# Constant matmuls in TensorE's waits: the norms, the attention heads and the router of a two-layer hybrid encoder

## The chip, the cores and the metric

One core of one Trainium2 chip runs the whole kernel in one launch. The metric is the device time of one execution in microseconds. Engines are named as the profile names them: PE (TensorE, its weight loads apart as PEld), DVE (VectorE), ACT (ScalarE), POOL (GpSimd) and SP (SyncE, which here issues the weight DMAs). "Clock" is the TensorE clock that was granted, 1.00 for 2.4 GHz and 0.50 for 1.2 GHz.

## The reference, cut to what matters

256 tokens of width 1024 go through two layers in float32. Each layer is a token mixer and a channel mixer, each between two norms.

```python
def rmsnorm(u, g):
    r = uf * lax.rsqrt(jnp.mean(uf * uf, axis=-1, keepdims=True) + EPS)
    return (r * g.astype(jnp.float32)).astype(u.dtype)

for l in range(DEPTH):                                   # DEPTH = 2
    shift, scale, gate = ada_modulation(c, w_ada[l, 0], b_ada[l, 0])
    h = rmsnorm(x, g_norm[l, 0]) * (1.0 + scale) + shift
    y = hybrid_mixer(h, ...)                             # one input projection, three groups, one output projection
    x = x + gate * rmsnorm(y, g_norm[l, 1])
    shift, scale, gate = ada_modulation(c, w_ada[l, 1], b_ada[l, 1])
    h = rmsnorm(x, g_norm[l, 2]) * (1.0 + scale) + shift
    if l % 2 == 0: y = swiglu(h, ...)                    # dense, width 3584
    else:          y = moe_swiglu(h, ...)                # top 2 of 8 experts, each of width 3584
    x = x + gate * rmsnorm(y, g_norm[l, 3])
```

The mixer's three groups are differential attention (4 heads; each subtracts one softmax from another), an mLSTM in matrix form (6 heads) and latent attention (6 heads, keys and values from a low-rank projection, a rotary part). The router of the last channel mixer is a product of h with eight columns, from which the two largest are taken per token.

## The kernel before, in words

Activations lie transposed: `xT` and `hT` hold the 1024 features as 8 tiles of 128 partitions by 256 tokens. Each engine has one program in the order in which it is written; semaphores join them. PE has eight PSUM banks: two (`PG`), four (`Y`) and two (`TRB`, called `tr`), which take turns in a ring whose order is the list `tr_names()`: each use of a `tr` bank has a name, and `take_tr(name)` (L779) makes PE wait until the use before it in the same bank, two names earlier in the list, has been read out. Weights of the mixers and the dense layer stream in one order through seven slots of 1 MB (`ring`); SP issues the next load when PE has read the slot's last user.

The pieces that the change touches, in the order of PE's program:

- `stats(kind, n, q)` (L785), the sums of a norm, seven times: "pre" 0 before mixer 0, "post" 0 behind it, "pre" 1, the dense layer, "post" 1, "pre" 2 before mixer 1, "post" 2, "pre" 3. PE adds up squares that ACT has written (L793, bank "partial"), DVE copies the sums out, PE turns them into columns (L798, bank "total"), DVE scales, POOL takes the root (L2287), DVE builds a diagonal (L1761), and PE lays it over all partitions (L803, bank "laid", the bank that "partial" had). DVE copies that out as `rsb` and multiplies. PE waits for the diagonal with `diag_ready`.
- `ada_rows` (L817) and `ada_columns` (L828) make shift, scale and gate from c. They stand between a "post" and a "pre" norm in some places and among the mixer's pieces in others. None stands between "post" 2 and "pre" 3.
- `at(h)` (L924) transposes the weights of differential head h, from DVE's combined scores (`combined`, L1837). at(0) and at(1) come before the projection of the mLSTM's output gate, at(2) and at(3) after it and after `ada_columns`. Directly after at(3) come the score units 0 to 3 of the latent heads, `c_unit(u)` (L914 the product of 96 rows, L916 a mask of one row).
- Then "ao" (L1041), the product of the transposed weights with the values, 24 products of 64 columns; then the projection of the mLSTM's values (L885); then `pt(u)` (L934), which transposes the exponentials of latent unit u, in the order pt(0), c_unit(4), pt(1), c_unit(5), pt(2) to pt(5), and an `ada_rows`. The ring's order there is at2, at3, ao, pt0, pt1: pt1 has the bank of "ao", which DVE empties when it scales the differential heads' output (L1942), after the mLSTM's values (L1933), a sum (L1936) and a root on POOL (L2283).
- Later in the mixer: the mLSTM's weights (L1069 to L1077, per head), its outputs (L1090, L1104) and the output projection (L1130).
- After "pre" 3: the router (L1183), whose products wait one by one for `h_ready` (ACT's shift of h), 16 transposes of h (L1187), the logits (L1193), and from there DVE's choice of experts.

`ident` is the 128 by 128 identity and `con[:, C_IOTA:C_IOTA + T]` 256 columns of running numbers, both loaded once at the start.

Of the kernel before, what the change touches and what calls it, by code (L numbers as in the profile page):

```python
# [25 lines left out]
T, D, L = 256, 1024, 2  # L26
# [27 lines left out]
C_ID, C_TRI, C_CAUS, C_MU, C_MK, C_IOTA, C_ROT, C_FREQ, C_SEL, C_END = 0, 128, 256, 384, 512, 640, 1152, 1184, 1185, 1193  # L54
# [192 lines left out]
def build(nc, ap, out, ypairs):  # L247
# [13 lines left out]
    with ExitStack() as ctx:  # L261
# [35 lines left out]
        con = sb("con", [P, C_END])  # L297
# [151 lines left out]
        ident = con[:, C_ID:C_ID + P]  # L449
# [236 lines left out]
        def sc_done(kind, i, l):  # L686
            name = ((kind, i), l)
            return sc_free[SC.bank(name)], SC.before(name) + 1
# [75 lines left out]
        def _(pe):  # L764
            mm = nc.tensor.matmul
# [13 lines left out]
            def take_tr(name):  # L779
                b = TR.bank(name)  # L780
                if TR.before(name):
                    pe.wait_ge(tr_free[b], TR.before(name))
                return tr[b]

            def stats(kind, n, q):  # L785


                bank = take_tr((kind, n, "partial"))
                for k in range(KD):
                    if k % 2 == 0:  # L790
                        pe.wait_ge(sq_ready, 4 * q + k // 2 + 1)
                    g = 32 * (k % 4)
                    last = mm(bank[g:g + 32, 0:T], ones[:, 0:32], scr[:, k, :], start=(k < 4), stop=(k >= 4))  # L793
                last.then_inc(tr_full, 1)
                bank = take_tr((kind, n, "total"))
                pe.wait_ge(*tr_done(kind, n, "partial"))
                for b in range(TB):
                    last = mm(bank[:, b:b + 1], s4[:, b * P:(b + 1) * P], ones[:, 0:1], start=True, stop=True)  # L798
                last.then_inc(tr_full, 1)
                bank = take_tr((kind, n, "laid"))  # L800
                pe.wait_ge(diag_ready, q + 1)
                for b in range(TB):
                    last = mm(bank[:, b * P:(b + 1) * P], ones[:, :], diag[:, b, :], start=True, stop=True)  # L803
                last.then_inc(tr_full, 1)
# [63 lines left out]
            def mixer(l):  # L868
# [50 lines left out]

                def at(h):  # L920
                    bank = take_tr((f"at{h}", l))
                    pe.wait_ge(combined, AH * l + h + 1)
                    for i in range(3):
                        last = nc.tensor.transpose(bank[:, i * P:(i + 1) * P], aA[:, h % 2, i * P:(i + 1) * P], ident)  # L924
                    last.then_inc(tr_full, 1)

                def pt(u):
                    p, b = u // 2, u % 2
                    bank = take_tr((f"pt{u}", l))
                    pe.wait_ge(*sc_done("c", u, l))  # L930
                    for j in range(2):
                        for kb in range(b + 1):
                            i = j * (b + 1) + kb
                            last = nc.tensor.transpose(bank[:, i * P:(i + 1) * P],  # L934
                                                       E[:, u % 4, j * T + kb * P:j * T + (kb + 1) * P], ident)
                    last.then_inc(tr_full, 1)
# [4 lines left out]
                for b in range(TB):  # L941
                    bank = take_pj((f"lat{b}", l))
# [5 lines left out]
                bank = take_pj(("va", l))  # L948
# [6 lines left out]
                bank = take_tr(("lx", l))  # L955
# [7 lines left out]
                bank = take_tr(("lz", l))  # L963
# [4 lines left out]
                bank = take_tr(("lf", l))  # L968
# [13 lines left out]
                for p in range(3):  # L982
                    bank = take_pj((f"uq{p}", l))
                    for j in range(2):
# [3 lines left out]
                                  start=False, stop=True)  # L988
                    last.then_inc(pj_full, 1)
                for p in range(3):  # L990
                    bank = take_pj((f"uk{p}", l))
# [5 lines left out]
                for b in range(TB):  # L997
                    bank = take_pj((f"uv{b}", l))
                    last = mm(bank[:, 0:CH * CV].rearrange("p (h c) -> p h c", h=CH), ckT[:, b * P:(b + 1) * P], wv,
                              start=True, stop=True)  # L1000
# [12 lines left out]
                for i in range(4):  # L1013
                    bank = take_sc((("rot", i), l))
                    src = qall[CN:CN + CR, 2 * i:2 * i + 2, :].rearrange("p h t -> p (h t)") if i < 3 else zT[CN:CN + CR, :]
                    n = 2 * T if i < 3 else T
# [16 lines left out]
                bank = take_tr(("ao", l))  # L1033
# [3 lines left out]
                for b in range(TB):  # L1037
                    for h in range(AH):
                        o = bank[:, (b * AH + h) * AV:(b * AH + h + 1) * AV]
                        for kb in range(b + 1):  # L1040
                            last = mm(o, aT[:, h, (b + kb) * P:(b + kb + 1) * P], va[:, kb, h * AV:(h + 1) * AV],  # L1041
                                      start=(kb == 0), stop=(kb == b))
                last.then_inc(tr_full, 1)
                s0, s1 = slot("in", keys[10]), slot("in", keys[11])
                for b in range(TB):
                    bank = take_pj((f"vb{b}", l))
# [10 lines left out]
                bank = take_tr(("gt", l))  # L1057
# [8 lines left out]
                for h in range(BH):  # L1066
                    bank = take_sc((("w", h), l))
# [6 lines left out]
                    bank = take_sc((("s", h), l))  # L1074
# [3 lines left out]
                       start=True, stop=True).then_inc(sc_full, 1)  # L1078
# [6 lines left out]
                for b in range(TB):  # L1085
                    bank = take_tr((f"co{b}", l))
# [11 lines left out]
                for b in range(TB):  # L1098
                    bank = take_tr((f"bo{b}", l))
# [8 lines left out]
                for i in range(4):  # L1108
                    bank = take_tr((f"mt{i}", l))
# [16 lines left out]
                for c in range(D // SW):  # L1126
                    s = slot("out", c)
                    for j in range(2):
                        for k in range(KD):
                            last = mm(Yk[:, 2 * c + j, :], ring[:, s, k, j * P:(j + 1) * P], mixT[:, k, :],  # L1130
                                      start=(k == 0), stop=(k == KD - 1))
# [11 lines left out]
            for i, (name, m) in enumerate((("param1", 124), ("param2", 112))):  # L1143
                bank = take_tr(name)
                nc.tensor.transpose(bank[:, 0:m], prow[0:m, i, :], ident[0:m, 0:m]).then_inc(tr_full, 1)
            bank = take_tr("lam")
# [30 lines left out]
            stats("post", 2, 5)  # L1177
            stats_pre(3, 6)
            bank = take_tr("router")
            for k in range(KD):  # L1180
                pe.wait_ge(h_ready, 3 * KD + k + 1)
                g = 32 * (k % 4)
                last = mm(bank[g:g + 32, 0:T], wr[:, k, :], hT[:, k, :], start=(k < 4), stop=(k >= 4))  # L1183
# [1197 lines left out]
```

## Time and profile before

| | us |
|---|---|
| median of 3 runs | 1907.81 (1906.05 to 1909.73) |
| profiled execution | 1906.16 |
| its span, first to last instruction | 1904.2 |
| PE busy | 1650.5 (87%) |
| DVE, ACT, POOL busy | 700.8, 535.3, 63.0 |
| mean granted TensorE clock | 0.90 |

Times in the rows below are microseconds from the start of the span. A float32 matmul is recorded as two instructions and its transposes as one. The chain that ended last is the path that set the end: a piece on it, made shorter, moves the end until another path is longer.

### The profile page before, as it was taken

Reading aid. Unit: us, or ns where it says so; the run is one execution under the profiler, and the core shown is the slowest. Engines: PE = TensorE matmul, PEld = TensorE weight load, DVE = VectorE, ACT = ScalarE, POOL = GpSimd, SP = SyncE. Lnnn points to the kernel's source line nnn. Section 1 sums busy time; section 2 is a strip of 40 time slices with the busy share of each in tenths; the row PEclk is TensorE's granted clock in tenths of the full one; section 3 lists DMA queues with packets and bytes.
Section 4 is the critical chain, followed back from the end, with each engine's and each line's share of the span. In section 5 each row is a group of like instructions: output and inputs, shape, how many; then the busy total and the mean of one; then the engine's idle time right before and its main releaser. Section 6 shows DMA issues by size and latency. Waiting matters only on the chain.

```text
span 1904.2 us, 31801 instructions
## 1 busy us (share of the span) xinstructions
PE 1650.5 (87%) x12994; PEld 1241.9 (65%) x12995; DVE 700.8 (37%) x1019; ACT 535.3 (28%) x724; POOL 63.0 (3%) x67
## 2 busy tenths in 40 slices
PE   3899996999998999966666899989998669999895
PEld 1767775999987667745444687547776546666552
DVE  1134216445532242140000786116664115555312
ACT  1132104333321231020000665015552024444101
POOL 0000000000000000000000000000000000000002
PEclk9997688999999877868777899999999879999998
DMA  5733345655525133258999999998566997554694
GB/s 214 273 139 126 133 155 221 247 195 184 192 94 199 34 144 133 89 243 327 419 421 419 421 407 372 395 420 346 233 265 238 401 419 290 199 199 199 262 417 186
DMA packets 76980, 488.89 MB, mean 257 GB/s; under 512 B 12097, under 2 KB 16461, under 8 KB 18957
## 3 DMA queue, kind: packets, MB, share of 16 engines
q1 hardware_dynamic: 71616, 478.02, 62.8%
q10 hardware_dynamic: 4620, 6.41, 1.0%
q8 instruction: 122, 2.00, 0.4%
q0 software_dynamic: 576, 2.10, 0.3%
q14 instruction: 46, 0.37, 0.1%
HBM read 482.56 MB, written 3.93 MB: 255 GB/s over the span
## 4 chain that ended last, share of the span: by engine, by line
PE 77%; DMA 10%; issue 4%; DVE 3%; ACT 2%; ACTq 2%; POOL 1%; SPq 1%; POOLq 0%; DVEq 0%
PE PG L1302 13%; DMA arena<-in_experts 8%; PE PG L1246 7%; PE Y L1352 6%; PE Y L877 4%; PE PG L1291 4%; PE Y L1258 4%; PE TRB L1231 3%; PE Y L885 3%; PE Y L1130 3%; PE PG L841 3%; PE PG L842 3%; PE PG L843 3%; PE TRB L817 3%; PE Y L1341 2%
## 5 line engine op out<-in xcount | busy, mean ns | idle before, releaser
L1420 ACT ACTIVATE arena<-PG 128x256 f32<-128x256 f32 (+2 forms) x169 | 58.2, 344 | 734.7 <-PE PG L1246 355.9
L1246 PE MATMUL PG<-ring,mixT 128*32 128x128 f32 (+1 forms) x1920 | 118.5, 347 | 65.2 <-issue 65.2
L2192 DVE COPY arena<-TRB 128x64 f32<-128x64 f32 (+1 forms) x98 | 24.8, 253 | 359.9 <-PE TRB L1231 359.9
L1246 PEld LDWEIGHTS PG<-ring,mixT 128*32 128x32 f32 (+1 forms) x1920 | 89.2, 136 | 98.2 <-issue 82.6
L1246 PE MATMUL PG<-arena,mixT 128*32 128x128 f32 (+1 forms) x1664 | 103.7, 359 | 41.4 <-issue 41.3
L841 PE MATMUL PG<-h_parts,parts 128*128 128x256 f32 x448 | 128.0, 286 | 10.2 <-DVE parts L2068 10.2
L842 PE MATMUL PG<-h_parts,parts 128*128 128x256 f32 x448 | 127.6, 285 | 0.0
L843 PE MATMUL PG<-h_parts,parts 128*128 128x256 f32 x448 | 127.6, 285 | 0.0
L1246 PEld LDWEIGHTS PG<-arena,mixT 128*32 128x32 f32 (+1 forms) x1664 | 80.3, 142 | 69.8 <-issue 56.5
L1420 ACT ACTIVATE parts<-ring 128x2048 fp32r<-128x2048 f32 x63 | 120.0, 1911 | 13.4 <-PE Y L843 8.3
L2068 DVE TENSOR_TENSOR parts<-ring,parts 128x2048 fp32r<-128x2048 f32 x42 | 95.9, 2291 | 25.7 <-ACT parts L1420 25.6
L841 PEld LDWEIGHTS PG<-h_parts,parts 128*128 128x128 f32 x448 | 86.9, 194 | 10.8 <-DVE parts L2068 10.4
L877 PE MATMUL Y<-hT,ring 128*128 128x256 f32 x416 | 93.6, 385 | 0.0
L1231 PEld LDWEIGHTS TRB<-con,arena 64*128 64x128 f32 (+1 forms) x448 | 64.0, 195 | 42.7 <-issue 34.0
L1231 PE MATMUL TRB<-con,arena 64*128 64x128 f32 (+1 forms) x448 | 87.6, 312 | 4.1 <-DVE arena L2170 4.1
L1302 PE MATMUL PG<-parts,rope_parts 128*128 128x512 f32 x312 | 89.0, 407 | 0.0
L842 PEld LDWEIGHTS PG<-h_parts,parts 128*128 128x128 f32 x448 | 87.0, 194 | 0.0
L843 PEld LDWEIGHTS PG<-h_parts,parts 128*128 128x128 f32 x448 | 86.9, 194 | 0.0
L877 PEld LDWEIGHTS Y<-hT,ring 128*128 128x128 f32 x416 | 79.4, 193 | 11.2
L2170 DVE TENSOR_TENSOR arena<-PG,arena 64x128 f32<-64x128 f32 (+2 forms) x140 | 52.3, 373 | 88.6 <-ACT arena L1420 85.6
L1352 PE MATMUL Y<-h_parts,parts 128*128 128x512 f32 x312 | 81.0, 401 | 0.0
L1352 PEld LDWEIGHTS Y<-h_parts,parts 128*128 128x128 f32 x312 | 56.5, 188 | 27.2 <-issue 15.9
(360 smaller groups left out, 2884.1 us busy)
## 6 DMA issues: line engine op xcount, KB each, us to landing
ring<-in_experts SPq DMA_DIRECT2D x168, 1024.0 KB, 13.7
arena<-in_experts SPq DMA_DIRECT2D x168, 1024.0 KB, 17.1
ring<-in_weights SPq DMA_DIRECT2D x116, 1024.0 KB, 6.0
ring<-in_weights SPq DMA_DIRECT2D x4, 512.0 KB, 4.0
ypairs<-hT ACTq DMA_DIRECT2D x3, 512.0 KB, 7.8
tok<-in_x ACTq DMA_DIRECT2D x1, 1024.0 KB, 13.8
result<-scr SPq DMA_DIRECT2D x2, 512.0 KB, 2.6
ring<-in_weights SPq DMA_DIRECT2D x2, 432.0 KB, 6.1
```

Source lines behind the costliest of these rows:

```text
L841: mm(out_, w_hi[w][:, c], x[0], start=first, stop=False, skip_group_check=True)
L842: mm(out_, w_hi[w][:, c], x[1], start=False, stop=False, skip_group_check=True)
L843: return mm(out_, w_lo[w][:, c], x[0], start=False, stop=last, skip_group_check=True)
L877: last = mm(bank_part, ring[:, s, k, c:c + m], hT[:, k, :], start=(k == 0), stop=(k == KD - 1))
L1231: last = mm(tr[u % 2][:, f * P:(f + 1) * P], actK[r, u % 2, f * P:(f + 1) * P], ident[r, :], start=True, stop=True)
L1246: last = mm(bank[i * n:(i + 1) * n, 0:width], xe[:, k, 0:n], w[k // 4][:, k % 4, i * width:(i + 1) * width], start=(k == 0), stop=(k == KD ...
L1258: last = mm(o, actT[:, s % 2, f, 0:n], w[:, f, c:c + width], start=(s == 0 and f == 0), stop=(s == STAGES - 1 and f == 1))
L1291: last = mm(PG[g * m:(g + 1) * m, i, 0:width], xe[:, h * KD // 2 + k, j * P:j * P + m], w[:, k, g * width:(g + 1) * width], start=(h == 0 ...
L1302: last = mm(bank, x[j][:, h * KD // 2 + k, :], w[:, k, :], start=(opens and k == 0), stop=(closes and k == KD // 2 - 1))
L1352: last = mm(o, a[:, u % 2, f, :], w[:, f, c:c + width], start=(opens and s == 0 and f == 0), stop=(closes and s == STAGES - 1 and f == 1))
L1420: return nc.scalar.activation(out_, in_, func, **kw)
L2068: V.tensor_tensor(w_lo[d % SPLITS], ring[:, slot_of[slot_of_dense(d)], :, :].rearrange("p k c -> p (k c)"), w_hi[d % SPLITS].bitcast(F32), ...
```

## The change

A helper `busy(bank, n)` issues n matmuls of the identity with 256 columns of the constants into a bank that PE has just taken; nothing reads what they write, as the next real matmul into the bank starts anew. It is called in seven kinds of places: three matmuls in each norm between the taking of the "laid" bank and the wait for the diagonal; six more in "pre" 3 between the taking of the "partial" bank and the wait for the squares; four and two in at(2) and at(3), and four in pt(1), between the taking of the bank and the wait for what is transposed; three before the router's products. Nothing else is moved, removed or waited for.

```diff
+            def busy(bank, n):
+
+                for _ in range(n):
+                    mm(bank[:, 0:T], ident, con[:, C_IOTA:C_IOTA + T], start=True, stop=True)
+
             def stats(kind, n, q):
                 bank = take_tr((kind, n, "partial"))
+                if (kind, n) == ("pre", 3):
+                    busy(bank, 6)
                 for k in range(KD):
...
                 bank = take_tr((kind, n, "laid"))
+                busy(bank, 3)
                 pe.wait_ge(diag_ready, q + 1)
...
                 def at(h):
                     bank = take_tr((f"at{h}", l))
+                    if h >= 2:
+                        busy(bank, 4 if h == 2 else 2)
                     pe.wait_ge(combined, AH * l + h + 1)
...
                 def pt(u):
                     p, b = u // 2, u % 2
                     bank = take_tr((f"pt{u}", l))
+                    if u == 1:
+                        busy(bank, 4)
                     pe.wait_ge(*sc_done("c", u, l))
...
             bank = take_tr("router")
+            busy(bank, 3)
             for k in range(KD):
                 pe.wait_ge(h_ready, 3 * KD + k + 1)
```

## Rows read from the trace of the kernel before

**Rows 1.** The page: the chain that ended last, shares by engine.

```profile
PE 77%; DMA 10%; issue 4%; DVE 3%; ACT 2%; ACTq 2%; POOL 1%; SPq 1%; POOLq 0%; DVEq 0%
```

**Rows 2.** PE's waits: releaser; us in total, times, longest.

```profile
PE TRB L803 <- DVE diag L1761: 11.7, 7, 1.8
...
PE TRB L934 <- DVE tok L1942: 4.4, 2, 2.2
```

**Rows 3.** Stretches, PE alone: length, PE busy (instructions), granted clock, DMA share, GB/s.

```profile
160.70:175.40 14.70, 13.77 (x35) 0.50 0.10 41
...
181.10:184.50 3.40, 3.40 (x9) 0.50 0.00 0
193.00:197.10 4.10, 1.91 (x12) 1.00 0.66 236
198.20:204.40 6.20, 5.56 (x20) 0.50 0.26 108
...
210.20:215.20 5.00, 5.00 (x29) 1.00 0.80 293
215.20:231.70 16.50, 16.50 (x48) 0.50 0.39 165
736.40:744.30 7.90, 7.90 (x44) 1.00 0.88 338
...
816.00:834.40 18.40, 10.48 (x44) 0.50 1.02 426
```

**Rows 4.** The chain in order of time: start, us, what.

```profile
39.78 6.04 PE TRB L817 x64
45.84 4.81 DMA ring<-in_weights
...
258.73 27.88 PE Y L1130 x128
```

**Rows 5.** Timeline, norms and router: start, us, instruction [idle before, releaser].

```profile
34.28 1.01 PE L798 MATMUL TRB<-ones,s 128*128 128x1 f32 x4 [0.53 <-DVE s L1756]
37.00 1.20 PE L803 MATMUL TRB<-diag,ones 128*128 128x128 f32 x4 [1.71 <-DVE diag L1761]
...
255.22 1.06 PE L1115 MATMUL TRB<-con,tok 128*128 128x128 f32 x8 [0.63 <-DVE tok L1996]
...
292.20 0.68 PE L803 MATMUL TRB<-diag,ones 128*128 128x128 f32 x4 [1.63 <-DVE diag L1761]
...
566.95 1.19 PE L803 MATMUL TRB<-diag,ones 128*128 128x128 f32 x4 [1.64 <-DVE diag L1761]
...
820.87 1.07 PE L793 MATMUL TRB<-scr,ones 128*32 128x256 f32 x4 [3.27 <-ACT scr L1420]
...
830.72 3.77 PE L1183 MATMUL TRB<-hT,wr 128*32 128x256 f32 x16 [1.67 <-ACT hT L1420]
...
834.41 2.94 PE L1187 MATMUL Y<-con,hT 128*128 128x128 f32 x16
```

**Rows 6.** Timeline, differential heads 2 and 3 of layer 0.

```profile
159.98 0.52 PE L924 MATMUL TRB<-con,arena 128*128 128x128 f32 x3 [2.03 <-DVE arena L1837]
161.63 0.87 PE L924 MATMUL TRB<-con,arena 128*128 128x128 f32 x3 [1.13 <-DVE arena L1837]
```

**Rows 7.** Timeline, score units 0, 1 and 4 of layer 0's latent heads.

```profile
162.30 0.63 PE L914 MATMUL Y<-arena 96*128 96x128 f32 x2
...
165.03 1.22 PE L914 MATMUL Y<-arena 96*128 96x256 f32 x2
...
193.28 0.39 PE L914 MATMUL Y<-arena 96*128 96x128 f32 x2
...
194.43 0.48 PE L916 MATMUL Y<-con 1*128 1x128 f32 x2
```

**Rows 8.** Timeline, layer 0, before the transposes of latent unit 1.

```profile
196.38 0.69 DVE L1942 TENSOR_TENSOR tok<-TRB,rs 128x512 f32<-128x512 f32 x1 [1.01 <-POOL rs L2283]
...
197.13 0.66 PE L934 MATMUL TRB<-con,arena 128*128 128x128 f32 x4 [2.22 <-DVE tok L1942]
```

## The prediction

> **What bounds the kernel now.** I read the chain that ended last first: 77% of the span is on PE [rows 1], so what PE does faster or later moves the end unless something hides it. Next came the waits of PE, summed by line, to see what the added matmuls can fill. The seven norms wait 11.7 us in all for DVE's diagonal, and the latent heads' transposes 4.4 us in two waits of 2.2 us [rows 2]. That is little, and the matmuls cannot shorten any of it, since none of them does what is waited for. What they can change is TensorE's clock, so the third view was the table of stretches with the granted clock [rows 3]. There the reader is to see stretches at 0.50 (1.2 GHz) in which PE is busy all the time: 160.7 to 175.4 us, 198.2 to 204.4, 215.2 to 231.7, 816.0 to 834.4. Each of the first, second and fourth begins at or just after one of the waits to be filled; the third begins in the middle of work.
>
> **What one added matmul costs.** It is 128 rows by 128 columns on 256 columns of float32, which PE records as two instructions. The output projection has the same shape: 128 instructions, so 64 matmuls, take 27.88 us [rows 4], 0.436 us each, at 2.4 GHz. At 1.2 GHz, 8 instructions of that shape fill 181.1 to 184.5 us (the ninth began before) [rows 3]: 0.85 us each. There are 21 in the seven norms, 6 more in the last, 12 in the differential heads, 8 in the latent heads and 3 in the router: 50, or 21.8 us of PE time at the fast clock. They cost nothing where they start at the beginning of a wait that is longer than they are.
>
> **The norms.** Three take 1.31 us fast and 2.55 us slow; the waits are 1.63 to 1.71 us [rows 5]. Fast they fit, with 0.3 us left; slow they make the laid matmuls 0.7 to 0.9 us late. The bank that they write was emptied before the wait began, so they start at once.
> - Norm before layer 0's mixer: no work of weight precedes it and its laid matmuls take 1.20 us, the slow form [rows 5]. The matmul before ends its issue near 35.1 us, plus 2.55 gives 37.65 against 37.00: +0.65. Behind it stands a chain without slack: the first adaLN product of 6.04 us, whose end lets the next weight tile of 4.81 us be loaded [rows 4]. From above 0.9; from below, should the clock rise for that product, about half of 6.04 less 0.65, so -2.4. I take +0.65.
> - Second and third norm: the laid matmuls take 0.68 us already (292.20) [rows 5]. The adaLN product behind the second would be faster, but the squares that follow come from ACT later than it ends; and behind the third PE waits 10 us for DVE's split weights. Nothing.
> - After the dense layer, before layer 1's mixer and after that mixer: three laid pairs at 1.19 to 1.20 us (566.95 stands for them) against 0.68, because the clock falls in the wait [rows 5]. Filled, PE is busy for about 4/5 of these stretches and I expect the fast clock: 3 x -0.52 = -1.55. DVE's copy and all behind it follow. At the other end the clock falls anyway: 0.
> - The last norm: the six take 2.62 us fast in a wait of 3.27 us for ACT's squares [rows 5], so no cost. But these squares come in four bursts, PE is idle most of that time, and the clock may be down when the three matmuls for the laid pair come: +0.9 then, -0.5 if it is up. I take 0. The router's matmuls follow ACT's shifts one by one (wait 1.67 us, three fast fillers 1.31) and gain nothing; the 16 transposes behind them take 2.94 us, where eight at the fast clock take 1.06 [rows 5]: 16 x 0.13 = 2.1, so -0.8. Bounds 0 and -0.8.
>
> The transposes are a place to weigh a rule. The rows show one at 0.13 us in a fast stretch and 0.18 in the router's, so transposes do follow the clock. The Trainium skill (TensorE: Matmul & The Clock Gate, section "Part 4: PE-mode transpose") says that the fast clock does not engage for transposes; by that the -0.8 goes and the sum below would end 0.8 us higher. The trace disagrees, by these two rows.
>
> **Differential heads 2 and 3.** Both wait for DVE's combined scores: 2.03 and 1.13 us [rows 6], and as long in layer 1. Their banks were empty before, so the filling starts at once: 4 x 0.436 = 1.75 and 2 x 0.436 = 0.87. Both fit at the fast clock, which holds here as a long projection ends just before. Today the clock falls at 160.7, and the four score units of the latent heads run slowly from 162.30 to 175.4, 13.1 us [rows 3, 7]. The first takes 2.73 us (162.30 to 165.03); its like in a fast stretch (the fifth) takes from 193.28 to 194.9, 1.6 us [rows 7]: a factor 0.58. All four at the fast clock would save 5.5 us per layer. How long does it hold? These units are small (96 rows, and one row for the mask) and PE reloads weights half of the time. The nearest rows are the mLSTM weights, also small: the clock fell 5.0 us after they began in layer 0 and 7.9 us in layer 1 [rows 3]. Here waits stand shortly before, so I take 4.0 us, the shorter row less a little: 4.0 us fast do what takes 6.9 slow, so -2.9 per layer, and -0.7 for the second head of layer 0 with the first matmuls of both: -6.5 in all. Bounds: 0 (the clock falls at once), and -5.5 per layer, or about -10 if it stays up through the 64-column products and the projection behind. What is late next: nothing on PE until the wait at 197, whose chain starts with PE's own last projection and moves with it; ACT's exponentials have time.
>
> **Latent head 1.** Here order decides. The wait of 2.22 us ends when DVE's scaling (196.38 to 197.07) has emptied the bank that the transposes write [rows 8]. In the code the four matmuls write that bank too, so they stand behind that wait, not in it; the scores' exponentials, for which the second wait asks, were done before. So they are pure delay: 4 x 0.436 = 1.75 us fast, 3.4 slow, per layer. Queued behind on PE: these transposes, the last score unit, four more pairs of transposes, an adaLN product; DVE and ACT wait for each. Do they buy the clock? The fifth score unit and the wait make 4 us of little work (193.0 to 197.1: 1.91 us busy), after which the clock is at 0.50 from 198.2 [rows 3]; most of the filling comes too late for that. From below: should the clock hold, the last unit and the adaLN product save about 1.3 and 1.9 us, so -1.4 net. I take 2.2 us, mostly fast with some slow: +4.4 in two layers.
>
> **Sum.** +0.65 - 1.55 + 0 - 0.8 - 6.5 + 4.4 = -3.8 us. The profiled execution took 1906.16 us (span 1904.2, 1.96 around it), so 1902.4. It lies 1.65 us below the median of the runs shown, within their spread. Everything up to the experts is one PE chain, and the experts' weights are fetched from the end of the second mixer on, so a shift there moves them as well.
>
> **Rivals.**
> - The clock holds through the score units. For it: it held 7.9 us through smaller work once [rows 3]. Against: it fell after 5.0 the other time. All four units: 2 x -2.6 more, 1897.2; with what follows them, down to 1888.
> - The filling at latent head 1 holds the clock and pays for itself: -4.4 - 2.8 against my sum, 1895. For it: PE would be busier in the stretch. Against: the 2.2 us of idleness come first.
> - The savings cancel: the clock falls at the first or second score unit (-1 to -2 per layer), against the same 4.4: 1905 to 1908. For it: the slow stretch 215.2 to 231.7 shows PE busy all along at the low clock [rows 3].
> - The other side: the filling at latent head 1 runs slowly. Its place is PE's stream behind the wait for DVE's scaling; it decides if the clock falls before 197.1 and not at 198.2, and if the score units lose theirs at once. Price: 2 x 3.4 there, 0.65 at the start, 0.9 at the last norm, nothing back: +8.4, 1914.6. For it: the fall came only 1 us after that wait [rows 3]. Against: the differential heads' filling lies in a full wait.
>
> **How the numbers follow.** A measurement of this kernel tells 0.2%, 3.8 us, from no change: faster means under 1904.0, slower over 1911.6. My forecast, 0.42: 1902.4, own range 1899 to 1906, faster in 0.27 of it. Clock held by the score units: 0.18, faster. Latent head 1 pays: 0.08, faster. Cancelled: 0.20, same. Other side: 0.12, slower in 0.11. Together faster 0.53, same 0.36, slower 0.11. The range of 8 in 10 leaves out the deep end of the first rival and most of the last: 1893 to 1911.
>
> **What would show it.** In the changed profile the laid pairs after the dense layer, before layer 1's mixer and after it take 0.68 us, and the first norm's start 0.65 us later after its mean. The first two score units of each layer take 1.6 and 2.1 us, with the clock falling inside the four. The wait before latent head 1 keeps its 2.2 us, with eight instructions on constants between it and the transposes. The router's 16 transposes take 2.1 us. I am wrong if the score units start at the low clock, if they never fall to it, or if the wait before latent head 1 shrinks by what is filled in.

## The result, and the profile after

| | before | after |
|---|---|---|
| median (4 runs each, side by side) | 1906.93 (1904.5 to 1909.73) | 1889.16 (1886.93 to 1890.16) |
| profiled execution, span | 1906.16, 1904.2 | 1886.93, 1885.1 |
| start to the first expert product | 861.29 | 845.02 |
| first expert product to the last transposes | 1017.36 | 1013.79 |
| mean granted clock | 0.900 | 0.919 |

The ratio after to before is 0.9907 [0.9893, 0.9922]: 17.8 us faster, where 3.8 were forecast. The direction was right; the time lies 4 us under the low end of the range. The profiles differ by 19.2 us: 16.3 less ahead of the experts, 3.6 less in the expert loop, which the change doesn't touch, and 0.7 more behind it.

Three views answer to those of before. The chain of the changed kernel has the same owner as [rows 1]:

```profile
PE 78%; DMA 8%; issue 4%; DVE 3%; ACT 2%; ACTq 2%; POOL 1%; SPq 1%; POOLq 0%; DVEq 0%
```

In PE's waits, the 11.7 us that the seven laid matmuls waited for DVE's diagonal [rows 2] are gone from the top of the list: the fillers (L788) occupy them. The wait in front of latent head 1 is as long as before, but now it is the fillers that wait:

```profile
PE PG L1259 <- issue: 104.0, 34, 7.3
PE TRB L800 <- ACT scr L1433: 17.2, 8, 12.3
...
PE TRB L788 <- DVE tok L1955: 4.4, 2, 2.2
```

The table of stretches (PE alone; us, PE busy and instructions, granted clock, DMA share, GB/s) answers to [rows 3]. First the long stretch before the experts, in the kernel before:

```profile
45.00:833.00 788.00, 727.11 (x4683) 0.87 0.44 166
```

and in the kernel after, with pieces of it:

```profile
45.00:833.00 788.00, 737.66 (x4803) 0.90 0.44 169
...
160.70:164.30 3.60, 3.60 (x18) 1.00 0.06 23
164.40:181.40 17.00, 17.00 (x53) 0.50 0.00 1
...
206.00:212.20 6.20, 6.20 (x33) 1.00 0.98 407
212.20:223.90 11.70, 11.70 (x35) 0.50 0.32 137
...
617.00:626.70 9.70, 9.70 (x37) 1.00 0.14 57
...
805.00:819.00 14.00, 11.46 (x61) 1.00 1.01 425
```

PE is busy for longer in the same 788 us, as it also does the fillers, and yet it is further on at their end. The difference is the clock. The last norms, at 0.50 before (816.0 to 834.4), run at 1.00 from 805.0 to 819.0. The work from 617.0 to 626.7, which ran at 0.56 before (628.0 to 643.4 there), runs at 1.00 as well; the prediction did not speak of it. After the differential heads the clock holds for 3.6 us into the score units and then falls, much as forecast.

In the timeline the instructions of [rows 5 to 8] read so in the kernel after (start, us, instruction, idle before and its releaser):

```profile
35.13 2.91 PE L788 MATMUL TRB<-con 128*128 128x256 f32 x6
37.84 0.74 PE L811 MATMUL TRB<-diag,ones 128*128 128x128 f32 x4
...
40.02 3.66 PE L825 MATMUL TRB<-ring,ccol 128*32 128x256 f32 x64
...
160.71 0.39 PE L922 MATMUL Y<-arena 96*128 96x128 f32 x2
...
162.27 0.70 PE L922 MATMUL Y<-arena 96*128 96x256 f32 x2
...
164.36 0.80 PE L922 MATMUL PG<-arena 96*128 96x128 f32 x2
...
193.39 1.99 PE L788 MATMUL TRB<-con 128*128 128x256 f32 x8 [2.22 <-DVE tok L1955]
195.22 0.60 PE L946 MATMUL TRB<-con,arena 128*128 128x128 f32 x4
...
200.73 3.66 PE L825 MATMUL TRB<-ring,ccol 128*32 128x256 f32 x64
...
559.67 0.71 PE L811 MATMUL TRB<-diag,ones 128*128 128x128 f32 x4
...
572.01 10.70 PE L893 MATMUL Y<-ring,hT 128*128 128x256 f32 x64 [1.45 <-ACT hT L1433]
...
619.00 0.67 PE L998 MATMUL Y<-arena 128*96 128x256 f32 x2
...
705.72 2.46 PE L788 MATMUL TRB<-con 128*128 128x256 f32 x8 [2.21 <-DVE tok L1955]
...
716.07 5.95 PE L825 MATMUL TRB<-ring,ccol 128*32 128x256 f32 x64
...
816.12 3.41 PE L1196 MATMUL TRB<-hT,wr 128*32 128x256 f32 x16 [0.28 <-ACT hT L1433]
819.46 1.97 PE L1200 MATMUL Y<-con,hT 128*128 128x128 f32 x16
```

The first projection of layer 1, at 572.01 in the changed kernel, reads so in the kernel before:

```profile
580.33 12.44 PE L885 MATMUL Y<-ring,hT 128*128 128x256 f32 x64 [1.24 <-ACT hT L1420]
```

Three things are to be seen. The first norm's fillers run at the low clock and make the laid matmuls late, as forecast (37.84 against 37.00), but in this execution the adaLN product behind them takes 3.66 us in place of 6.04. The same fillers at latent head 1 are followed by an adaLN product of 3.66 us in layer 0 and of 5.95 in layer 1: the clock held in one layer and not in the other. And the gains stand on work behind the waits, not on the waits. The profiled execution of the changed kernel is the fastest of its four, 2.2 us under their median, so its stages add up to a little more than the medians differ by.

### The profile page after: what moved, and what is told of

It is laid out like the page before. It is cut to its first block, busy times and chain, and to the rows that moved or that the text cites. A ratio compares the mean times of both kernels' runs of the same rounds, so it can differ in the third digit from the quotient of the medians.

```text
span 1885.1 us, 31986 instructions
## 1 busy us (share of the span) xinstructions
PE 1648.1 (87%) x13094; PEld 1249.5 (66%) x13095; DVE 701.0 (37%) x1019; ACT 535.2 (28%) x724; POOL 63.0 (3%) x67
## 4 chain that ended last, share of the span: by engine, by line
PE 78%; DMA 8%; issue 4%; DVE 3%; ACT 2%; ACTq 2%; POOL 1%; SPq 1%; POOLq 0%; DVEq 0%
PE PG L1315 12%; PE PG L1259 8%; PE Y L1365 6%; PE Y L885 5%; PE PG L1304 4%; DMA ring<-in_experts 4%; PE Y L1271 4%; PE TRB L1244 3%; PE Y L893 3%; PE Y L1142 3%; PE PG L849 3%; PE PG L850 3%; PE PG L851 3%; DMA arena<-in_experts 3%; PE Y L1354 2%
## 5 line engine op out<-in xcount | busy, mean ns | idle before, releaser
L2081 DVE TENSOR_TENSOR parts<-ring,parts 128x2048 fp32r<-128x2048 f32 x42 | 95.9, 2292 | 25.7 <-ACT parts L1433 25.6
L885 PEld LDWEIGHTS Y<-hT,ring 128*128 128x128 f32 x416 | 80.6, 196 | 11.7
```

Source lines behind the costliest of these rows:

```text
L885: last = mm(bank_part, ring[:, s, k, c:c + m], hT[:, k, :], start=(k == 0), stop=(k == KD - 1))
L2081: V.tensor_tensor(w_lo[d % SPLITS], ring[:, slot_of[slot_of_dense(d)], :, :].rearrange("p k c -> p (k c)"), w_hi[d % SPLITS].bitcast(F32), ...
```

## The experiments

All runs below were timed beside the kernel before, in five rounds. "Front" is the time from the start to the first expert product and "loop" from there to the last transposes, both in the profiled execution. A "dummy" is a matmul of 32 by 32 on one column, put where PE waits anyway: it adds instructions to PE's program, and next to no work.

**Parts of the change alone.** The first four leave parts of the 50 fillers out.

e1_norms: 30 fillers, in the norms and the router.

```diff
-                    if h >= 2:
-                        busy(bank, 4 if h == 2 else 2)
...
-                    if u == 1:
-                        busy(bank, 4)
```

> Only the fillers of the norms and the router (30 of the 50 matmuls). By the forecast they bring 1.7 us. By the stage-by-stage comparison of the two traces (theory A, each filler pays where it stands): 2.9 at the first norm and the adaLN product behind it, 2.8 from the dense layer's end to layer 1's first projection, 3.9 from the last norm to the routing: 9.6 us, so about 1897.5. If the fillers matter mostly by moving later work against the clock's falls (theory B), the number is not tied to these places and the parts will not add up to the whole.

Measured: 1899.76, ratio 0.9974 [0.9961, 0.9988]; front 847.09, loop 1019.86. Its 12 runs fall into two groups, 1894.8 to 1900.4 and 1904.5 to 1907.4. The profiled execution is the fastest of the 12, 5.0 us under their median; in it the norms alone give 14.2 of the 16.3 us by which the change shortens the front.

e2_at: 12 fillers, in the differential heads.

```diff
+                    if h >= 2:
+                        busy(bank, 4 if h == 2 else 2)
```

> Only the fillers ahead of differential heads 2 and 3 (12 matmuls). Forecast: 6.5 us less. Theory A, from the two traces: 2.9 in layer 0 and 2.3 in layer 1, 5.2 us, about 1902. Theory B: anything from 0 to 12, since the later stages are met at another time.

Measured: 1909.03, 1.0008 [0.9999, 1.0017]; front 857.88 (3.4 less than before), loop 1026.09 (8.7 more).

e3_pt: 8 fillers, in latent head 1.

```diff
+                    if u == 1:
+                        busy(bank, 4)
```

> Only the four fillers ahead of latent head 1 (8 matmuls in two layers). Forecast: 4.4 us slower than before, pure delay. Theory A, from the traces: they delayed layer 0 by 1.8 and gave back 3.7, and delayed layer 1 by 2.3 with nothing back: within 2 us of before. Rival of the prediction (they keep the clock up and pay): 2 to 6 us faster.

Measured: 1924.62, 1.0086 [1.0070, 1.0101]; front 866.33 (+5.0), loop 1034.10 (+16.7). Most of the loss lies in the loop, which has no filler in it.

e4_no_pt: the change without latent head 1's fillers, 42 left.

```diff
-                    if u == 1:
-                        busy(bank, 4)
```

> The whole change without the fillers ahead of latent head 1. Forecast's view (they are pure delay): 4.4 us faster than the change, about 1885. Theory A: within 2 us of the change, 1889. If they pay for themselves: 1891 to 1895.

Measured: 1889.17, 0.9912 [0.9898, 0.9927], the same as the change; front 843.83 (1.2 less than after), loop 1016.66 (2.9 more).

The parts do not add up as long as the loop's length moves by itself, so that came next.

**The loop.** e6_shift8: no filler, eight dummies at the start, as many extra matmuls as e3. `idle(n)` issues n dummies.

```diff
+            def idle(n):
+                for _ in range(n):
+                    mm(TRB[0:32, 0, 0:1], ones[0:32, 0:32], ones[0:32, 0:1], start=True, stop=True)
...
+            idle(8)
```

> The kernel before with 8 tiny matmuls while x is loaded: as many PE instructions as the fillers ahead of latent head 1 alone add, and none in their place. Those alone took the loop from 1017.4 to 1034.1 us. Theory P: the loop takes about 1034 and the kernel about 1923. Theory C: 1017 and 1906.

e5_shift50: the same with 25 dummies there and 25 in the wait ahead of the dense layer.

```diff
+            idle(25)
...
+                    if t == 0:
+                        for _ in range(25):
+                            mm(PG[0:32, 0, 0:1], ones[0:32, 0:32], ones[0:32, 0:1], start=True, stop=True)
```

> The kernel before with 50 tiny matmuls (32 rows and columns, one column of data; nothing reads them) in two waits of PE that are there anyway: 25 while x is loaded, 25 before the dense layer. As many PE instructions ahead of the expert loop as in the change, and no filler in any of its places. Theory P (the expert loop's length hangs on where its instructions lie): the loop takes 1013.8 us from the first expert product to the last transposes, as with the change, and not 1017.4 as before; the time is 3 to 4 us under before, and the rest of the change's gain, some 14 us, is the fillers' own. Theory C (the expert loop varied by chance or by the clock): 1017 and the time of before.

e13_control50: all 50 dummies ahead of the dense layer.

```diff
+                    if t == 0:
+                        for _ in range(50):
+                            mm(PG[0:32, 0, 0:1], ones[0:32, 0:32], ones[0:32, 0:1], start=True, stop=True)
```

> No filler in any place; 50 tiny matmuls (5.6 us) in PE's 10 us wait before the dense layer, as many instructions as the change. If the loop's length hangs on where it lies: 1013 to 1015 us from the first expert product to the last transposes and 1903 to 1904 for the kernel, all of it from the loop. If the 4.5 us of the earlier control came from its 25 tiny matmuls at the start: here the time of before, less the loop's 3.

Measured: e6 1921.69, 1.0082 [1.0068, 1.0095], front 863.62, loop 1034.13; e5 1902.51, 0.9976 [0.9965, 0.9987], front 859.93, loop 1017.13; e13 1903.11, 0.9983 [0.9971, 0.9995], front 861.86, loop 1013.53. Eight matmuls that do nothing lengthen the loop by as much as e3's eight fillers, 16.8 us against 16.7. It is no accident of one execution: e6's five runs lie between 1919.6 and 1922.7, the 21 of the kernel before beside them between 1901.7 and 1910.3. PE is busy in the loop for as long as before, so the whole of it is waiting (stretches, the kernel before and e6):

```profile
861.29:1878.65 1017.36, 888.07 (x8120) 0.93 0.83 336
```

```profile
863.62:1897.75 1034.13, 888.68 (x8121) 0.92 0.81 331
```

These waits are put down to "issue", at the experts' products and, in e6, at the last transposes (L1414; 1.3 us before). In the view of waits first the kernel before, then e6, then e13:

```profile
PE PG L1246 <- issue: 106.5, 38, 7.5
...
PE PG L1291 <- issue: 11.7, 2, 7.0
```

```profile
PE PG L1257 <- issue: 111.7, 36, 9.0
...
PE PG L1302 <- issue: 17.8, 3, 7.7
...
PE PG L1414 <- issue: 8.4, 2, 5.9
```

```profile
PE PG L1254 <- issue: 101.6, 34, 7.4
...
PE PG L1299 <- issue: 7.8, 1, 7.8
```

So the loop's length hangs on the instructions that stand ahead of it in PE's program, and, as e3 and e6 show, not on the work that they do. Their number does not settle it: e5 was expected at the change's 1013.8 and has 1017.1, with 50 extra matmuls like e13. e13, with as many extra matmuls as the change and the change's loop (1013.5 against 1013.8), is the fair base: of the 17.8 us about 3.5 are the loop's, and the fillers themselves are worth 1903.1 - 1889.2 = 13.9. e3 and e6 are such a pair too, with eight extra matmuls and loops of 1034.1 in both: there latent head 1's fillers cost 1924.6 - 1921.7 = 2.9.

**Is it the array's work?** e7_one_row: all 50 fillers in their places, of the same columns, but on one row of the array instead of 128.

```diff
-                    mm(bank[:, 0:T], ident, con[:, C_IOTA:C_IOTA + T], start=True, stop=True)
+                    mm(bank[:, 0:T], ident[0:1, :], con[0:1, C_IOTA:C_IOTA + T], start=True, stop=True)
```

> The change with every filler on one row of the array and not on 128: the same count and columns, so the same time on PE, in the same places. If the fillers work by the clock and the array's rows count for it: nothing is gained in the norms and at the heads, the fillers run slowly where the clock is down, and the stages ahead of the experts take as long as before or up to 8 us longer (with the loop of the change, 1904 to 1911). If any occupation of PE holds the clock, or the fillers help in another way (keeping PE's queue going): 1889.

Measured: 1911.73, 1.0026 [1.0013, 1.0039]; front 866.62, loop 1013.89. It is 8.6 us over the control and 22.6 over the change. Its fillers are as long as the change's (eight instructions in 1.99 us at the high clock, first fence, its timeline), and the clock behind them is not the change's (second fence, its stretches):

```profile
159.05 1.99 PE L788 MATMUL TRB<-con 1*128 1x256 f32 x8
...
161.53 1.97 PE L788 MATMUL TRB<-con 1*128 1x256 f32 x4
```

```profile
158.50:162.50 4.00, 3.98 (x18) 0.90 1.00 397
162.50:176.50 14.00, 14.00 (x36) 0.50 0.08 33
...
820.00:840.50 20.50, 19.86 (x72) 0.51 1.02 425
```

So neither the filling of the queue nor PE's being occupied was enough; the rows of the array that the fillers use made the difference.

**Which norms?** From here dummies make up the number to 50 where it is less, so that the control is the base. In e9, e10 and e11 these (47, 44 and 35) stand where e13 has them; the code is cut to the norms' lines, against the kernel before in e9 and e10 and against the changed kernel in e11, which has no fillers in the heads either. e8_norms_at50: e1 and 20 dummies at the start.

```diff
-                    if h >= 2:
-                        busy(bank, 4 if h == 2 else 2)
...
-                    if u == 1:
-                        busy(bank, 4)
...
+            idle(20)
```

> Only the fillers of the norms and the router (30), with 20 tiny matmuls while x is loaded, so that the expert loop lies as in the change. In the profile of the norms alone the stages ahead of the experts were 14.2 us shorter; my forecast gave these fillers 1.7. Theory P and the profile: 14 for the stages and 3.6 for the loop, 1889 to 1893. If the forecast's price of the norms is right: 1901.

e9_first_norm: the three fillers of "pre" 0 alone.

```diff
+                if (kind, n) == ("pre", 0):
+                    busy(bank, 3)
```

> Of the fillers only the three of the first norm, and 47 tiny matmuls in PE's 10 us wait before the dense layer, so that the expert loop has as many instructions ahead of it as with the change. Forecast: 0.65 us slower. From the traces of the change: the laid matmuls come 0.8 late, but the clock is up for the adaLN product behind them, 2.5 us earlier in all by the second one; 2 to 3 us faster outside the loop, if nothing later takes it back.

e10_dense_to_mixer: the six of the two norms between the dense layer and mixer 1.

```diff
+                if (kind, n) in (("post", 1), ("pre", 2)):
+                    busy(bank, 3)
```

> Only the fillers of the two norms between the dense layer and layer 1's mixer (6), and 44 tiny matmuls before the dense layer. Forecast: 1.0 us faster (two pairs of laid matmuls). By the local sum of the trace of the change: 2.8, the first projection at the high clock too. If these fillers are also why the score and up-projections of layer 1 no longer lose the clock some 50 us later (in five profiles with the fillers or their one-row form they do not, in five without they do): 8 to 9 us faster outside the loop.

e11_last_norms: the 15 behind mixer 1, the router's among them.

```diff
-                busy(bank, 3)
+                if (kind, n) in (("post", 2), ("pre", 3)):
+                    busy(bank, 3)
```

> Only the fillers of the two last norms and of the router (15), and 35 tiny matmuls before the dense layer. Forecast: 1.3 us faster (0.5 for the laid pair, 0.8 for the router's transposes). From the traces: 3.5 to 4 us, since the second laid pair, the sums in columns, the router's tail and the logits run at the high clock too.

Measured: e8 1890.71, 0.9924 [0.9906, 0.9942], front 845.03, loop 1016.76; e9 1901.98, 0.9970 [0.9959, 0.9981], loop 1014.60; e10 1900.42, 0.9963 [0.9948, 0.9977], loop 1013.47; e11 1899.07, 0.9955 [0.9943, 0.9968], loop 1013.94. Against the control the norms together are worth 12.4 us in a loop 3.2 us longer, the parts 1.1, 2.7 and 4.0: 7.8. None of the three parts carries it. In e9's profile, which is close to its median, the adaLN product behind the filled first norm takes 5.43 us and not the change's 3.66:

```profile
40.14 5.43 PE L824 MATMUL TRB<-ring,ccol 128*32 128x256 f32 x64
```

The 4.6 us between 7.8 and 12.4 are not accounted for: no part has the six fillers of the second and third norm, so some of it may be theirs and not an effect of the parts on each other.

**The heads.** e14_at_at50: e2 and 38 dummies. e15_pt_at50: e3 and 42 dummies. The dummies stand where e13 has them; e15's code is this, and e14's has `range(38)` and e2's lines.

```diff
+                    if u == 1:
+                        busy(bank, 4)
...
+                    if t == 0:
+                        for _ in range(42):
+                            mm(PG[0:32, 0, 0:1], ones[0:32, 0:32], ones[0:32, 0:1], start=True, stop=True)
```

> Only the fillers ahead of differential heads 2 and 3 (12), with 38 tiny matmuls before the dense layer. Forecast for them: 6.5 us, so 6.5 under the control. From the trace of the change 5.2. If they pay only through where later work meets the clock: no fixed number, 0 to 10 under the control.

> Only the fillers behind the wait of latent head 1 (8), with 42 tiny matmuls before the dense layer. Forecast: 4.4 us over the control. If they hold the clock often enough to pay: at the control or under it.

Measured: e14 1899.12, 0.9954 [0.9941, 0.9968], front 853.00, loop 1016.65; e15 1906.27, 0.9996 [0.9986, 1.0007]. Against the control the differential heads' fillers gain 4.0 us, 7.1 if the loop's 3.1 are taken out, and latent head 1's lose 3.2. The profile of e15 is its fastest of 12 runs, 1893.6, 12.7 under its median, and is not used for its price.

**Latent head 1 filled ahead of the wait.** e12_ahead_of_wait: pt's four fillers go into the bank of score unit 5, which is free by then, ahead of the wait for DVE's scaling.

```diff
                 def pt(u):
-                    if u == 1:
-                        busy(bank, 4)
...
                 c_unit(4)
+                busy(take_sc((("c", 5), l)), 4)
                 pt(1)
```

> The change with the four fillers of latent head 1 moved ahead of the taking of its bank, into the bank of score unit 5, which is free by then: now they lie in the 2.2 us wait and not behind it. If the fillers behind the wait are pure delay of 1.8 us per layer, as forecast, and these hold the clock: 4 to 8 us faster than the change, 1881 to 1885. If the clock falls all the same: 3 to 4 us faster, 1886. If the delay bought the clock, as in layer 0 of the change, and the new place does no better: 1889.

Measured: 1879.81 (1876.38 to 1885.46), 0.9862 [0.9842, 0.9882]: 9.4 us less than the change, with the loop 3.0 us longer. Its timeline, and its stretch behind it:

```profile
187.42 1.99 PE L788 MATMUL Y<-con 128*128 128x256 f32 x8
189.71 0.66 PE L944 MATMUL TRB<-con,arena 128*128 128x128 f32 x4 [0.30 <-DVE tok L1954]
...
195.28 3.66 PE L825 MATMUL TRB<-ring,ccol 128*32 128x256 f32 x64
```

```profile
190.20:205.00 14.80, 13.46 (x121) 1.00 0.49 188
206.90:241.00 34.10, 32.58 (x160) 0.50 0.11 46
```

The wait of 2.22 us is down to 0.30, PE has done the fillers in it, and the clock is 1.00 all through what the kernel before did at 0.50 from 198.2 [rows 3]. The change had this stretch at the high clock too in layer 0; in layer 1, where its adaLN product took 5.95 us, e12's takes 4.78. Beside e4, which lacks these four and has the same loop (1016.7 against 1016.8), the fillers in the wait are worth 1889.2 - 1879.8 = 9.4. Not all of that is shown to be theirs: in the profiled executions e12 begins pt(0), which stands ahead of the moved fillers, 3.7 us before the change and 4.0 before e4, and up to there the three run the same instructions.

e16_heads_held: e12 and one more filler in front of each of the mLSTM's twelve heads, to hold the clock that falls at 206.9.

```diff
                 bank = take_sc((("w", h), l))
+                busy(bank, 1)
```

> The last kernel (fillers of latent head 1 moved into the wait) with one more filler per head in the mLSTM weights, 12 in all, 0.44 us each at the high clock: 5.2 us of delay, as PE waits for nothing there. If the clock falls there because the array is little used, and one dense matmul in 2.3 us is enough: the weights of four heads per layer take 2.3 + 0.4 us and not 4.4, and the products of 64 columns behind them may run at the high clock too: 7 to 20 us faster in two layers less the 5.2, 1866 to 1878. If not enough: 5 to 8 us slower, 1885 to 1888. The expert loop may move by some us as well, which its own length will tell.

Measured: 1901.64, 0.9971 [0.9960, 0.9983], 21.8 us over e12 (front 853.67 against 832.77). The clock fell even earlier:

```profile
199.60:203.90 4.30, 4.30 (x22) 1.00 0.79 288
203.90:226.00 22.10, 22.10 (x60) 0.50 0.32 134
```

There is no wait there to fill, so each filler is paid in full: the six of layer 0 add 5.9 us, two of them 0.63 us each and four 1.15. The rest of what this layer lost, 4.2 us of 10.1, goes with the clock's earlier fall: a head takes 4.3 us at the low clock and 2.3 at the high one. The loop is 1020.33, 3.5 longer than e12's.

## Where the 16 microseconds ahead of the experts came from

The same instructions stand in every kernel's timeline, so their starts can be subtracted. The table gives, against the control e13, how much earlier (minus) each kernel's profiled execution starts the instruction named.

| instruction, its start in e13 | after | e8: norms | e4: no pt | e14: heads | e12 | e5: no filler |
|---|---|---|---|---|---|---|
| behind the first adaLN pair, 56.7 | -2.8 | -2.9 | -0.8 | -1.7 | -2.1 | -1.6 |
| transposes of at(3), layer 0, 162.0 | -1.7 | -1.7 | +0.3 | -0.6 | -2.2 | -0.3 |
| end of score unit 1, 168.4 | -4.5 | -2.3 | -2.5 | -3.4 | -5.0 | -0.9 |
| pt(1), 197.6 | -2.4 | -2.9 | -3.9 | -4.8 | -7.9 | -1.6 |
| adaLN behind pt(5), 204.8 | -4.1 | -2.3 | -3.1 | -3.9 | -9.5 | -1.0 |
| mLSTM, fourth head, 220.2 | -8.1 | -5.0 | -6.0 | -6.9 | -13.6 | -3.7 |
| norm behind the dense layer, 573.1 | -9.3 | -6.0 | -7.1 | -5.9 | -14.7 | -2.4 |
| second projection, layer 1, 593.1 | -10.6 | -7.3 | -8.4 | -5.9 | -16.0 | -2.4 |
| latent up-projection, layer 1, 630.2 | -11.2 | -7.9 | -9.0 | -5.9 | -16.6 | -2.5 |
| behind it, 643.4 | -16.8 | -13.5 | -14.5 | -5.9 | -22.1 | -2.4 |
| transposes of at(3), layer 1, 689.6 | -16.8 | -13.5 | -14.6 | -6.0 | -22.2 | -2.4 |
| end of score unit 1, layer 1, 695.4 | -19.1 | -13.2 | -16.9 | -8.2 | -24.5 | -2.5 |
| mLSTM, fourth head, layer 1, 744.5 | -13.0 | -13.5 | -14.1 | -9.0 | -25.7 | -2.4 |
| router, 831.3 | -15.2 | -15.6 | -16.3 | -9.0 | -27.8 | -2.4 |
| expert choice, 846.7 | -16.6 | -16.9 | -17.8 | -9.1 | -29.1 | -2.4 |

Each column is one execution, and so is the control. The last column shows what that means: e5 has no filler, and yet it is 1.6 us ahead of the control at 56.7 and 3.7 at the mLSTM's fourth head. In the mLSTM the clock falls during the fourth head in e5 and during the third in the control; the same step, 2.7 to 3.0 us between 204.8 and 220.2, is in e8, e4 and e14, none of which has a filler there. So a step of up to 3 us is shown to be the fillers' doing only where several kernels with them have it and those without have not.

The largest single step is one that the prediction has no term for: 5.5 us between 630 and 643, in layer 1's latent up-projection. Nothing is filled there. In the control the clock falls inside it:

```profile
627.80 0.67 PE L992 MATMUL Y<-arena 64*96 64x256 f32 x2
628.40 0.82 PE L991 MATMUL Y<-arena 128*96 128x256 f32 x2
629.15 1.17 PE L992 MATMUL Y<-arena 64*96 64x256 f32 x2
```

One and the same product goes from 0.67 to 1.17 us. The control's table of stretches has this for it, and the kernel before the same 0.56 there; the changed kernel does this work at 1.00 (617.0 to 626.7 above):

```profile
628.00:643.40 15.40, 15.40 (x34) 0.56 0.07 27
```

It goes with the fillers of the two norms between the dense layer and mixer 1: after, e1, e4, e8, e10, e12, e16 and e7 have them and the step, and before, e2, e3, e5, e6, e9, e11, e13 and e14 have not. It is not theirs alone: e7's fillers are the one-row ones, and e15's profile has the step without any filler in a norm. The instructions that PE runs just before are the same in all. The profiles of e1, e7, e10 and e15 are executions 3.7 to 12.7 us under those kernels' medians, so one kernel seems to have the step in some executions and not in others: e10's median is only 2.7 us under the control, where its profile has the step and stands 7.4 earlier at the first expert product. I read it as an edge on which small differences of arrival decide, and the two groups of e1's runs fit that; but no run shifts the arrival alone, so this is argued and not shown.

## Why the prediction was wrong

**The first view was right in the main.** The front is a PE chain, and the matmuls shortened no wait: the one left, before latent head 1, kept its 2.22 us. What came back ahead of the experts came with the clock, 0.87 to 0.90 over the same 788 us. A mean of 0.87 of a clock of two levels is (1 - 0.87)/0.5 of 788 us, 205 us, at 0.50; 0.90 is 158 us. One reading in it was wrong: PE is not busy all the time from 816.0 to 834.4, but for 10.48 of 18.40 us [rows 3].

**The norms failed, at their sum of +0.65 - 1.55 + 0 - 0.8 = -1.7.** e8 measured -12.4. Four errors:
- First norm: +0.65 was the lateness of the laid matmuls, and it came (0.84). In some executions the bound of -2.4 came too, in the product behind: it takes 3.66 us in the profiles of after, e8, e12 and e16, but 5.24 to 5.43 in those of e1, e4 and e9, and 4.96 to 6.49 in those with no filler there. So what this term brings differs from profile to profile, and I took one end without a row that spoke for it. Alone (e9) it measured -1.1.
- Three laid pairs: they came at 0.71 (559.67) as forecast, but I priced the pairs alone. The first projection of layer 1 behind the second of them takes 10.70 us against 12.44 in the kernel before; 573.1 to 593.1 is -1.3 in the table. The two pairs between the dense layer and mixer 1, forecast at -1.0, measured -2.7 (e10).
- Last norms and router: the third pair's -0.5, "at the other end the clock falls anyway: 0" and -0.8 became -3.4 to -3.7 in the table (744.5 to 846.7) and -4.0 alone (e11). The clock was 1.00 through 805 to 819, with PE busy for 11.46 of the 14.00 us.
- The up-projection's -5.5, where an execution has it, has no place in the sum at all.

In the second and the third the failing step is the same: I priced a filled wait by the instruction that ends it, and not by the work behind it up to the clock's next fall. The first and the fourth are work behind too, but there the same kernel meets the clock in different ways, and what decides it stays open.

The transposes' term, -0.8, measured -1.0 (16 at 1.97 us against 2.94 [rows 5]). The rule weighed there (the Trainium skill, TensorE: Matmul & The Clock Gate, "Part 4: PE-mode transpose") does not hold for these transposes.

**The differential heads were right by their mechanism, and too large beside the norms.** Forecast: -6.5, with the clock falling inside the four units. The units took 1.6 us (160.71 to 162.27) and 2.1 (to 164.36), and the clock fell there. In the table the fillers cost nothing (the transposes of at(3) start no later than in e8), and from there to the end of unit 1 the change gains 2.8 us in layer 0 and 2.3 in layer 1, where e5 has 0.6 and 0.1. Alone (e14) it is -4.0 by the medians, -7.1 without the loop's 3.1. But on top of the norms the gain does not last: e4 against e8, whose loops are equal, is only 1890.7 - 1889.2 = 1.5 us better, less than the spread of either's runs, as e4 loses some in other places (the first norm's in this execution, the mLSTM of layer 1).

**Latent head 1 was right by its mechanism, and close by its price.** Forecast: +4.4 of pure delay behind the wait. e15 against the control: +3.2; e3 against e6: +2.9. In the table, after against e4: -0.2 from 168.4 to 220.2, where the clock held and paid the fillers back (the second rival), and +3.4 from 695.4 to 744.5, where it did not (my forecast). e12 shows the ordering argument from its other side: with the same four matmuls ahead of the wait the median is 9.4 us lower than with them behind it, though in the two profiles 3.7 us of the lead stand ahead of the four.

**"A shift there moves the experts as well" was wrong.** The loop is not of a fixed length: 1013.3 to 1034.1 us by what stands ahead of it. That gave the change 3.5 us which no term held. Neither the first rival (score units held), nor the cancelled case, nor the other side came. Added one after the other, with the loops of e8 and e4 taken out, the runs give -3.5 for the loop, -15.6 for the norms (e8 against the control), -1.5 for the differential heads (e4 against e8) and +2.9 for latent head 1 (after against e4). In place of 0, -1.7, -6.5 and +4.4 that is 1902.4 - 3.5 - 13.9 + 5.0 - 1.5 = 1888.5, against 1889.2 measured. The norms and the loop are the miss; that the heads gave less than forecast hid a part of it, which is luck. None of the prediction's own signs of being wrong came: they look at the score units and at latent head 1, and the miss lies elsewhere.

## What to carry to other kernels

Price a filler by the work behind it, up to the clock's next fall, and put it ahead of the wait it is to fill: a bank that is free by then does, and one that isn't turns the fill into delay. Here it paid in a wait only; in a stretch that is busy already (e16) each filler was paid in full. Any comparison that adds instructions ahead of a long loop needs a control with as many that do nothing, since here dummies alone moved the median from 1906 to 1922 or to 1903. And where the clock falls can differ between executions of one kernel, so a stage's gain in one profile needs the medians beside it: e15's profile lies 12.7 us under its median.

## What the runs showed of the chip that was not expected

The expert loop took 1017.4 us with nothing added, 1034.1 with 8 matmuls added (twice, as fillers and as dummies), 1013.3 to 1014.6 in seven kernels with 50 and 1016.7 to 1017.1 in four others with 50. The number is not all that decides, then; the time appears as PE's "issue" waits where it enters an expert's products. What separates the last two groups is open.

Full occupation did not keep the clock up: it fell in stretches in which PE was busy throughout (212.2 after; 203.9 in e16, where each head had one dense matmul among its small ones). And fillers of the same length and columns on one row of the array cost 22.6 us against those on 128.
